# Gate and up products of five of the eight FFN passes as seven block products (Strassen) in fp16

**Trace summary.** How to read it: one execution, slowest core, us unless ns; L and a number is a source line. 1 busy time by engine, 2 the same in 40 slices (tenths; PEclk the granted TensorE clock), 3 DMA queues, 4 the chain that set the end, 5 groups by cost and what they waited for, 6 DMA issues and landing times.

```text
span 3291.6 us, 62718 instructions; the slowest of 8 cores (3289.1 to 3291.6 us)
## 1 busy us (share of the span) xinstructions
PE 3266.1 (99%) x21644; PEld 2079.6 (63%) x21644; DVE 1860.6 (57%) x4083; ACT 725.9 (22%) x1356; POOL 442.5 (13%) x523
## 2 busy tenths in 40 slices
PE   8999999999999999999999999999999999999998
PEld 6666666666666666666666666666666666666665
DVE  7777587756677656443454445344757444444445
ACT  3222413223222333111211122111221211121113
POOL 0001300003200022000200011000221200020000
PEclk9999999999999999999999999999999999999999
DMA  8765788774788744444444344444344444355443
GB/s 184 148 107 88 119 150 135 125 115 68 123 135 122 106 75 66 70 86 71 72 74 75 66 70 78 71 72 75 67 74 74 73 71 69 67 105 99 74 74 87
DMA packets 197024, 302.90 MB, mean 92 GB/s; under 512 B 97520, under 2 KB 134000, under 8 KB 196720
## 3 DMA queue, kind: packets, MB, share of 16 engines
q0 software_dynamic: 62640, 227.08, 44.7%
q1 hardware_dynamic: 132448, 69.58, 8.6%
q10 hardware_dynamic: 1632, 2.23, 0.3%
HBM read 497.92 MB, written 30.06 MB: 160 GB/s over the span
## 4 chain that ended last, share of the span: by engine, by line
PE 96%; POOL 1%; DMA 1%; DVE 1%; issue 1%; ACT 0%; SPq 0%; ACTq 0%; DVEq 0%; POOLq 0%
PE ps L805 65%; PE ps L891 27%; PE ps L1036 2%; POOL sb_rstd L707 1%; DMA sb_x<-xT 1%; DVE sb_xnh L1410 0%; PE ps L861 0%; PE ps L980 0%; PE ps L993 0%; PE ps L957 0%; SPq L665 0%; DMA w_ys<-sb_U 0%; PE ps L793 0%; DVE sb_x L1397 0%; POOL sb_ssum L707 0%
## 5 line engine op out<-in xcount | busy, mean ns | idle before, releaser
L805 PE MATMUL ps<-sb_xnh,sb_wh 128*128 128x408 f16 (+1 forms) x12288 | 1914.1, 317 | 0.6 <-ACT sb_tmp L1189 0.6
L805 PEld LDWEIGHTS ps<-sb_xnh,sb_wh 128*128 128x128 f16 x12288 | 1195.8, 98 | 683.0 <-issue 2.6
L1436 DVE TENSOR_TENSOR sb_hid<-ps,sb_tmp 128x408 bf16<-128x408 f32 (+1 forms) x768 | 409.5, 535 | 1132.9 <-PE ps L805 997.9
L891 PE MATMUL ps<-sb_hid,sb_wbf 128*128 128x408 bf16 (+1 forms) x6048 | 940.2, 317 | 2.3 <-DVE sb_x L1446 2.1
L1446 DVE SCALAR_TENSOR_TENSOR sb_x<-ps,sb_x 128x408 f32<-128x408 f32 (+1 forms) x1536 | 765.4, 532 | 138.0 <-PE ps L891 83.8
L1189 ACT ACTIVATE sb_tmp<-ps 128x408 f32<-128x408 f32 (+1 forms) x768 | 359.8, 473 | 2103.3 <-PE ps L805 2089.3
L891 PEld LDWEIGHTS ps<-sb_hid,sb_wbf 128*128 128x128 bf16 x6048 | 590.8, 98 | 341.2 <-issue 5.5
L689 POOL DMA_DIRECT2D sb_wh<-wpc x256 | 136.1, 532 | 2078.4 <-PE ps L805 1278.0
L805 PE MATMUL ps<-sb_xn,sb_wbf 128*128 128x408 bf16 (+1 forms) x1920 | 296.5, 317 | 1.4 <-DMA sb_xn<-w_ys 0.9
L805 PEld LDWEIGHTS ps<-sb_xn,sb_wbf 128*128 128x128 bf16 x1920 | 187.3, 98 | 109.2 <-issue 2.4
L707 POOL TENSOR_TENSOR sb_rstd<-sb_rstd,sb_sq 128x1088 f32<-128x1088 f32 x72 | 179.8, 2497 | 50.7 <-ACT sb_sq L1117 44.1
(11 more groups left out here) (183 smaller groups left out, 998.6 us busy)
## 6 DMA issues: line engine op xcount, KB each, us to landing
sb_wh<-wpc POOLq DMA_DIRECT2D x256, 512.0 KB, 6.4
sb_wbf<-wpc POOLq DMA_DIRECT2D x174, 512.0 KB, 8.9
sb_cs<-w_cs SPq DMA_DIRECT2D x20, 408.0 KB, 6.7
sb_x<-xT SPq DMA_DIRECT2D x8, 544.0 KB, 16.3
w_xs<-sb_xn SPq DMA_DIRECT2D x16, 272.0 KB, 6.5
sb_U<-w_xs SPq DMA_DIRECT2D x128, 34.0 KB, 4.4
sb_xn<-w_ys SPq DMA_DIRECT2D x128, 34.0 KB, 6.8
yT<-sb_x SPq DMA_DIRECT2D x8, 544.0 KB, 9.0
```

The costliest lines, as they stand in the source:

```text
L805: mm = T.matmul(self.bank(g)[:, 0:nsz], w[:, k, :], xn[:, h, k, n0:n0 + nsz], start=(k == 0), stop=(k == KT - 1))
L891: mm = T.matmul(self.bank(g)[:, 0:nsz], wv[kk // 2][:, kk % 2, m * 128:(m + 1) * 128], self.hid[:, kk, n0:n0 + nsz], start=(kk == 0), stop ...
L1436: V.tensor_tensor(self.hid[:, j, n0:n0 + nsz], self.bank(self.g[("up", f, c, h, j, n)])[:, 0:nsz], self.tmp[u % 4][:, 0:nsz], ALU.mult).th ...
```

**Old kernel.**

| what | number |
|---|---|
| median of 3 runs | 3292.12 us (3292.0 to 3292.44) |
| the profiled execution | 3292.71 us, span of its slowest core 3291.6 us |
| PE busy | 3266.1 us, 99% of the span |
| DVE busy | 1860.6 us, 57% |
| ACT busy | 725.9 us, 22% |
| POOL busy | 442.5 us, 13% |
| chain that ended last | PE 96%, of it L805 (gate, up) 65%, L891 (down) 27% |
| L1410 DVE, one norm piece in fp16 | x168, mean 589 ns |
| L707 POOL, one addition of squares | x72, mean 2497 ns |
| ScalarE table load | mean 1283 ns |
| granted TensorE clock | 0.999 on every core |

**Computes.**

```python
def _ffn_half(x, g, w_gu, w_down):
    h = _rmsnorm(x, g)
    gate, up = jnp.split(h @ w_gu, 2, axis=-1)
    return (jax.nn.silu(gate) * up) @ w_down
# D_MODEL = 1024, D_FF = 4096; two layers, each with two FFNs:
#   x = x + 0.5 * ffn(x);  x = x + mixer(norm(x));  x = x + 0.5 * ffn(x)
# mixer of layer 0: S5 with a GLU; of layer 1: a gated convolution
```

**Change tried.** Five passes (all but the first two, and half 0 of the second FFN) make gate and up in another way, except for the last chunk of the last pass. For one unit, the eight channel tiles are split in two halves, gate and up are the two block rows, and the columns are split in two blocks of 544. The four block products over these halves are replaced by seven products, P1 to P7, of four accumulating steps each, on two PSUM banks of 272 columns each. Four sums of weight blocks are made for every unit by GpSimd (`pool_sums`), and four sums of blocks of the normed input for every pass by VectorE (`dve_sums`). P1, P6 and P5 open a pair of banks; P2, P7, P4 and P3 go on accumulating in a pair whose partial sum ScalarE or VectorE has read half-way. VectorE and ScalarE combine the parts. The down product of a chunk stands after the first unit of the next chunk, in place of after its own last unit. The S5 work and the norms are moved to other places between the units, and some buffers are laid out anew.

```diff
-        nc = bass.Bass("TRN2", target_bir_lowering=False)
+        nc = bass.Bass("TRN2", target_bir_lowering=False, dynamic_dma_scratch_size=4096)
...
+SERIES1 = [(1, c, 1) for c in range(8)] + [(2, c, 0) for c in range(8)] + [(2, c, 1) for c in range(8)]
+SERIES2 = [(3, c, 0) for c in range(8)] + [(3, c, 1) for c in range(7)]
+NSUM = 3
+HT = 5
+HW = 544
+SUB = 272
...
+        def product(w, nm, lead, pair):
+            self.g[(nm, w)] = len(self.gneed)
+            need = [self.bank_last[b] for b in pair if b in self.bank_last] if lead is None else [lead]
+            self.gneed.append(need)
+            self.gbank.append(pair[0])
+
+        def unit(w):
+            f, c, h, j = UNITS[w]
+            piece(("gu", f, c, h, j), f * 48 + c * 6 + (0, 8, 8, 24)[f] + j)
+            A, B, C = (0, 1), (2, 3), (4, 5)
+            product(w, "P1", None, A)
+            product(w, "P6", None, B)
+            product(w, "P2", (self.a_w, self.aw[(w, "T1")]), A)
+            product(w, "P7", (self.d_w, self.dw[(w, "U2")]), B)
+            product(w, "P5", None, C)
+            product(w, "P4", (self.d_w, self.dw[(w, "U3")]), B)
+            product(w, "P3", (self.d_w, self.dw[(w, "C22")]), C)
+            for b in A:
+                self.bank_last[b] = (self.a_w, self.aw[(w, "C11")])
+            for b in B:
+                self.bank_last[b] = (self.d_w, self.dw[(w, "C21")])
+            for b in C:
+                self.bank_last[b] = (self.d_w, self.dw[(w, "C12")])
+            ends(("gu", f, c, h, j))
...
+            for kind, k, m in self.at_piece.get(p, ()):
+                if kind == "add":
+                    self.pool_add(k, m)
+                else:
+                    self.pool_sums(k)
...
+    def pool_sums(self, w):
+
+        G = self.nc.gpsimd
+        P = self.piece[("gu", *UNITS[w])]
+        if w >= NSUM:
+            G.wait_ge(self.pe_grp, self.done("P3", w - NSUM))
+        G.wait_ge(self.ld_w[P % NWBF], 16 * (P // NWBF + 1))
+        a = self.wh[P % NWBF][:, :].rearrange("p (b k c) -> p b k c", b=4, k=4)
+        s = self.sums[w % NSUM]
+        G.tensor_tensor(s[:, 0], a[:, 2], a[:, 3], ALU.add).then_inc(self.p_s, 1)
+        G.tensor_tensor(s[:, 2], a[:, 0], a[:, 2], ALU.subtract).then_inc(self.p_s, 1)
+        G.wait_ge(self.p_s, 4 * w + 1)
+        G.tensor_tensor(s[:, 1], s[:, 0], a[:, 0], ALU.subtract).then_inc(self.p_s, 1)
+        G.wait_ge(self.p_s, 4 * w + 3)
+        G.tensor_tensor(s[:, 3], a[:, 1], s[:, 1], ALU.subtract).then_inc(self.p_s, 1)
...
+    def pe_series(self, chunks, w0):
+        for i, (f, c, h) in enumerate(chunks):
+            for j in range(4):
+                self.pe_unit(w0 + 4 * i + j)
+                if j == 0 and i > 0:
+                    self.pe_down(*chunks[i - 1])
+                u = 4 * c + j
+                if u in (12, 13):
+                    k, hn = SERIESNORM[(f, h)]
+                    self.pe_norm(k, hn, 3 if u == 12 else 5)
+
+    def pe_unit(self, w):
+
+        T = self.nc.tensor
+        f, c, h, j = UNITS[w]
+        if c == 0 and j == 0:
+            self.wait_norm({1: 2, 2: 3, 3: 5}[f], h)
+        P = self.piece[("gu", f, c, h, j)]
+        self.wait_piece(P)
+        a = self.wth(P)[:, :].rearrange("p (b k c) -> p b k c", b=4, k=4)
+        s = self.sums[w % NSUM]
+        x = self.xnh[:, h]
+        i = SUMS.index((f, h))
+        t = self.T[SUMBUF[i]]
+        t3 = self.third(f, h)
+        ops = {"P1": (a[:, 0], x[:, 0:4, 0:HW]), "P2": (a[:, 1], x[:, 4:8, 0:HW]), "P3": (s[:, 3], x[:, 4:8, HW:HC]),
+               "P4": (a[:, 3], t[:, 2]), "P5": (s[:, 0], t[:, 0]), "P6": (s[:, 1], t[:, 1]), "P7": (s[:, 2], t3)}
+        for nm in PRODUCTS:
+            g = self.g[(nm, w)]
+            self.open(g)
+            if nm == "P6":
+                T.wait_ge(self.p_s, 4 * w + 3)
+                if c == 0 and j == 0:
+                    T.wait_ge(self.d_T, 4 * i + 4)
+            if nm == "P3":
+                T.wait_ge(self.p_s, 4 * w + 4)
+            lhs, rhs = ops[nm]
+            out = self.pair(g)
+            new = nm in ("P1", "P6", "P5")
+            for b in range(2):
+                for k in range(4):
+                    mm = T.matmul(out[:, b, :], lhs[:, k, :], rhs[:, k, b * SUB:(b + 1) * SUB],
+                                  start=(new and k == 0), stop=(k == 3), skip_group_check=True)
+            mm.then_inc(self.pe_grp, 1)
+
+    def pe_down(self, f, c, h):
+
+        T = self.nc.tensor
+        w = UNITS.index((f, c, h, 0))
+        P = self.piece[("dn", f, c, h, 0)]
+        self.wait_piece(P)
+        self.wait_piece(P + 1)
+        wv = [self.wt(P + i)[:, :].rearrange("p (k c) -> p k c", k=2) for i in range(2)]
+        T.wait_ge(self.d_w, self.dw[(w + 3, "H1")])
+        T.wait_ge(self.d_w, self.dw[(w + 3, "H2")])
+        for m, n in DOWN:
+            n0, nsz = PC[n]
+            g = self.g[("down", f, c, h, m, n)]
+            self.open(g)
+            for kk in range(4):
+                mm = T.matmul(self.bank(g)[:, 0:nsz], wv[kk // 2][:, kk % 2, m * 128:(m + 1) * 128],
+                              self.hidt(w + kk)[:, n0:n0 + nsz], start=(kk == 0), stop=(kk == 3))
+            mm.then_inc(self.pe_grp, 1)
...
+    def act_series(self, chunks, w0):
+        A = self.nc.scalar
+        for i, (f, c, h) in enumerate(chunks):
+            for j in range(4):
+                w = w0 + 4 * i + j
+                self.act_first(w)
+                if w > w0:
+                    self.act_gate(w - 1)
+                self.act_own(w)
+                m = 4 * c + j - 2
+                if (f, h) in SQUARES and 0 <= m < KT:
+                    fp, hp = SQUARES[(f, h)]
+                    k, hn = SERIESNORM[(f, h)]
+                    A.wait_ge(self.d_x, self.xv(fp, 7, hp, m, 2))
+                    self.act_square(k, hn, m)
+                if 4 * c + j == 13:
+                    k, hn = SERIESNORM[(f, h)]
+                    self.act_norm(k, hn, 4)
+        self.act_gate(w)
+
+    def act_first(self, w):
+
+        A = self.nc.scalar
+        A.wait_ge(self.pe_grp, self.done("P1", w))
+        if w >= 2:
+            A.wait_ge(self.d_w, self.dw[(w - 2, "H1")])
+        A.activation(self.t1[w % 2][:].rearrange("p (b n) -> p b n", b=2), self.pair(self.g[("P1", w)]),
+                     AF.Copy).then_inc(self.a_w, 1)
+
+    def act_own(self, w):
+
+        A = self.nc.scalar
+        A.wait_ge(self.pe_grp, self.done("P2", w))
+        A.activation(self.sg[w % 2][:].rearrange("p (b n) -> p b n", b=2), self.pair(self.g[("P2", w)]),
+                     AF.Silu).then_inc(self.a_w, 1)
+
+    def act_gate(self, w):
+
+        A = self.nc.scalar
+        A.wait_ge(self.d_w, self.dw[(w, "C12")])
+        A.activation(self.u2[w % 2][:], self.u2[w % 2][:], AF.Silu).then_inc(self.a_w, 1)
...
+    def dve_series(self, chunks, w0):
+        for i, (f, c, h) in enumerate(chunks):
+            for j in range(4):
+                self.dve_unit(w0 + 4 * i + j, w0)
+                if j == 0 and i > 0:
+                    for m, n in DOWN:
+                        self.dve_add(*chunks[i - 1], m, n)
+                u = 4 * c + j
+                k, hn = SERIESNORM[(f, h)]
+                if 14 <= u < 26:
+                    self.dve_norm(k, hn, range(2 * (u - 14), 2 * (u - 13)))
+                if (f, h) == (1, 1) and c == 3:
+                    for q in range(3):
+                        self.dve_states(3 * j + q)
+                if 26 <= u < 30 and k in (3, 5):
+                    self.dve_sums({3: 2, 5: 3}[k], hn, u - 26)
+        self.dve_hid2(w0 + 4 * len(chunks) - 1)
+
+    def dve_sums(self, f, h, part):
+
+        V = self.nc.vector
+        i = SUMS.index((f, h))
+        x = self.xnh[:, h]
+        t = self.T[SUMBUF[i]]
+        b11, b12, b21, b22 = x[:, 0:4, 0:HW], x[:, 0:4, HW:HC], x[:, 4:8, 0:HW], x[:, 4:8, HW:HC]
+        if part == 0:
+            V.wait_ge(self.d_norm, 24 * (self.ni[({1: 2, 2: 3, 3: 5}[f], h)] + 1))
+            V.tensor_tensor(t[:, 0], b12, b11, ALU.subtract).then_inc(self.d_T, 1)
+        elif part == 1:
+            V.tensor_tensor(self.third(f, h), b22, b12, ALU.subtract).then_inc(self.d_T, 1)
+        elif part == 2:
+            V.wait_ge(self.d_T, 4 * i + 1)
+            V.tensor_tensor(t[:, 1], b22, t[:, 0], ALU.subtract).then_inc(self.d_T, 1)
+        else:
+            V.wait_ge(self.d_T, 4 * i + 3)
+            V.tensor_tensor(t[:, 2], b21, t[:, 1], ALU.subtract).then_inc(self.d_T, 1)
+
+    def dve_unit(self, w, w0):
+
+        V = self.nc.vector
+        i = w % 2
+        t1, u2, u3 = (z[i][:].rearrange("p (b n) -> p b n", b=2) for z in (self.t1, self.u2, self.u3))
+        V.wait_ge(self.pe_grp, self.done("P6", w))
+        V.wait_ge(self.a_w, self.aw[(w, "T1")])
+        V.tensor_tensor(u2, self.pair(self.g[("P6", w)]), t1, ALU.add).then_inc(self.d_w, 1)
+        if w > w0:
+            self.dve_hid2(w - 1)
+        V.wait_ge(self.pe_grp, self.done("P7", w))
```

(113 more changed lines are left out.)

189 lines of the change are left out of this document (118 added, 71 removed).

**After the run.** New time over old: 1.116, so slower.

The kernel became slower: 3680.9 us median (3666.08 to 3703.46) against 3292.12 us, a ratio of 1.116 with a 95% interval of 1.111 to 1.121. The profiled execution has spans of 3633.6 to 3679.8 us; it is read here on its slowest core, core 3. The mean granted clock of TensorE is 0.944 to 0.967, where it was 0.999. In each of the three executions two or four cores of one die ran at a lower clock than the rest and took some 20 to 70 us longer, so the difference between the fastest cores of two kernels is given beside that of the medians. Here it is 345 us (3633.6 against 3289.1), where the medians give 389.

What follows compares the result with a forecast made beforehand. It took TensorE to bound the kernel, on 96% of the chain. The count of columns gave 3148 us; added costs of 58, 25, 15 and 24 us made 3270 us, likely between 3200 and 3350.

Steps and rivals of the forecast that it cites:

- Seven products in place of eight: TensorE's block products: 7/8 of the columns, 6.45 us a unit instead of 7.37, taking 144 us away over 156 units.
- The tight reads between the products: TensorE waits for bank pairs to be read before P2, P7 and P4: about 0.37 us a unit, 58 us in all.
- VectorE's norm work between the units: Two norm pieces on VectorE make the next unit's first read some 0.55 us late, in 45 units 25 us.
- ScalarE's norm: ScalarE's norm with its table loads holds up P2 by about 3 us in five passes, 15 us.
- VectorE's input sums and the port with GpSimd: VectorE operations with both operands in SBUF beside GpSimd additions: most finds slack, 24 us put for it.
- The strongest way to slower: VectorE's product between the P7 and P4 reads, and norm pieces, each wait a whole GpSimd operation: 0.5 us a unit, 3345 us.

**Why the prediction was wrong.**

It said 3270 us, between 3200 and 3350, and put 0.60 on faster; the kernel took 3680.9 us.

- **Seven products in place of eight take 144 us away, to 3148 us.** Right as far as shown. With GpSimd's weight sums left out and the reads between products cut to half their columns the kernel took 3180 us, and a unit 6.49 us where 7/8 of the columns make 6.45.
- **The tight reads between the products cost 58 us, VectorE's norm work between the units 25, ScalarE's norm 15.** The sum came close, but not its first term. Without GpSimd's weight sums the kernel took 3276 us, which is 128 us above 3148, where these three terms give 98. The plain reads were put too low: a unit took 7.04 us, where 6.45 + 0.37 = 6.82 was forecast, so over 156 units they cost some 92 us and not 58. That leaves some 36 us for all else, VectorE's input sums with it; TensorE's waits for ScalarE's copy came to 5.0 us in that run.
- **VectorE's input sums and the port with GpSimd cost 24 us, since most of it finds slack.** This is the step that failed. With GpSimd's sums left out the changed kernel took 3276 us, and with them 3681: 405 us, or 364 us between the fastest cores of the two. That is the main cause of the slowdown, the port: VectorE's operations with both operands in SBUF stand still while GpSimd adds, TensorE waits for the read behind them, and its clock falls after the wait. TensorE waited 193 us for the read before the fourth product (P7), mostly behind norm pieces, and 79 us for the one before the sixth (P4), behind the second hidden product; without the sums the two came to 14 us. The forecast had seen such a wait in the trace of before, one VectorE operation held for one GpSimd addition (2.70 us beside 2.50), and erred on three points.
  - **It took the wait for one operation's.** GpSimd makes three sums back to back, and VectorE is not let in between them; one hidden product lasted 4.87 us, through the end of an addition for the norm and three sums. With a short gap put after each sum, and all the work kept, the kernel took 3418 us in place of 3681. So 263 of the 405 us (238 of 364 between the fastest cores) come from additions that follow each other without a gap, and 141 us (126) are left when there is one.
  - **It looked for slack in VectorE's total time.** The order has next to none. A product of TensorE takes 0.92 us and VectorE's read in it, with the way there and back, already a little more. The hidden product that took 4.87 us in place of 0.71 left TensorE idle for 3.4 us, in the middle of a unit.
  - **It left the clock out.** Behind a wait of 3.4 us the granted clock of the next 5 us was 0.66, where it had been 1.00. Over the run it fell from 0.999 to between 0.944 and 0.967; against full speed that is worth at most 3633.6 x 0.033 = 120 us on the core with the highest clock and 3679.8 x 0.056 = 206 us on the one with the lowest, some of it in time in which TensorE waited anyway. For the same 22,892 matmuls these two cores were busy for 3300 and 3362 us, where without sums the fastest and the slowest core were for 3209 and 3213; so some 92 to 148 us of the loss are slower matmuls, and the rest is waiting. In the profiled executions with gaps the clock was 0.990 to 0.993, and without sums 0.997 to 0.999. The clock was not changed alone.
- **The strongest way to slower: a whole GpSimd operation of waiting each time, 0.5 us more per unit, 3345 us.** The mechanism was the right one. Its size was less than that of one addition, 1.15 us, and the whole, with VectorE waiting through up to four additions and the clock behind it, came to 411 us above 3270 where this had put 75 (0.5 us in 156 units are 78). That this way was named does not make the forecast nearly right: it had no wait through several additions, and no clock.

That it is this hold-up between the two engines, and not some other effect of GpSimd's work, rests on one more run. With the SiLU operand of three in four hidden products moved into PSUM, and GpSimd's sums kept, those products took 712 ns, and none over 0.73 us though 43 of the 115 were issued beside an addition, while those left with both operands in SBUF took 1669 ns. The kernel took 3587 us, 94 us less (70 between the fastest cores). The wait behind the product fell from 79 to 20 us; the one that stands mostly behind the norm pieces, which still have their two large operands in SBUF, stayed at 195 us. No run took the norm pieces out of SBUF, so their share is read from the order of the work. Four such sums for each of the same units added to the kernel of before, whose hidden products read PSUM, cost only 44 us. There TensorE waited 19 us for late weights, and only some 5 us more than before for VectorE; a smaller buffer for GpSimd's DMA descriptors came with it, and the two were not tried apart.

The Trainium skill, page "SBUF — State Buffer", section "Who interferes with whom", says that a VectorE instruction with two SBUF inputs contends with a GpSimd instruction that reads SBUF, and that one with at most one SBUF input, outside the two-port modes, does not. The trace agrees, with 1669 against 712 ns. The same page of the Trainium skill, section "SBUF: two separate sides", says that whichever of the two starts first gets the shared pair of ports for the whole instruction, and the other blocks. Taken by that alone, VectorE would have come in behind the addition that it met. In this trace it was held through three further GpSimd additions that followed each other without a gap, 4.87 us, and the measurement decides.

**What to carry to other kernels.**

Before work is moved to GpSimd, list VectorE's operations that read two SBUF operands while it runs, and count how many GpSimd operations go back to back: the wait to allow for is that whole run, not one of them. Where VectorE is on a tight chain, keep one operand in PSUM, or put a semaphore wait between GpSimd's operations, which here gave back 263 us for one wait moved and one added. Where TensorE's order leaves less than one VectorE operation of slack, a sum of busy times doesn't bound the loss: here most of each wait came through to TensorE, and lost clock behind it.

**What the runs showed of the hardware that was not expected.**

- GpSimd's additions of 512 columns in fp16 took about 1.15 us each when nothing held them. Three of them, straight behind an addition of 2.50 us, shut a VectorE operation with both operands in SBUF out until it had lasted 4.87 us in place of 0.71. A gap of about 0.14 us, from one semaphore wait, was enough for VectorE to get in, and the GpSimd addition that was then issued took 1.46 us. A VectorE operation of the same size with one operand in PSUM took at most 0.73 us beside an addition.
- With short reads, seven products of eight matmuls with 272 columns took 6.49 us, 116 ns a matmul, with next to no cost seen for leaving a pair of banks half-way and taking its accumulation up again.
- A TensorE wait of 3.4 us, with the clock at 1.00 before it, was followed by 5 us with a granted clock of 0.66.
